# A hybrid decoder layer on eight cores: most weights used as fp32 where they land, stationary blocks in the compression, a half-row first normalisation, and own slots for the v rows, added by TensorE

### What is the reference?

```python
proj = h @ w_in[l]                                     # x: 512 x 1024
q, kc, vc, kslc, vslc, kwin, vwin, gates, z = jnp.split(proj, splits, axis=-1)
k_cmp = compress(kv(kc), cmp_pe_k[l], cmp_k_w1[l], cmp_k_w2[l])
v_cmp = compress(kv(vc), cmp_pe_v[l], cmp_v_w1[l], cmp_v_w2[l])
...
nsa_out = (g[:, :, 0] * o_cmp + g[:, :, 1] * o_slc + g[:, :, 2] * o_win).reshape(B, T, NSA_WIDTH)
pool_out = pool_mixer(z, pool_w[l], pool_scale[l])
mix = jnp.concatenate([nsa_out, pool_out], axis=-1) @ w_out[l]
h = layer_norm(ALPHA * h + mix, ln1_g[l], ln1_b[l])
ffn = peer(h, peer_wq[l], peer_subkeys[l], peer_u[l], peer_v[l])
h = layer_norm(ALPHA * h + ffn, ln2_g[l], ln2_b[l])

def compress(k_raw, pe, w1, w2):    # 31 windows of 32 tokens, 16 apart
    blocks = k_raw[:, idx] + pe[None, None, :, None, :]
    flat = blocks.transpose(0, 3, 1, 2, 4).reshape(B, G, n_cmp, CMP_BLOCK * dh)
    return jax.nn.gelu(flat @ w1, approximate=False) @ w2

def peer(h, wq, subkeys, u, v):     # 8 heads, the 16 best of 16384 experts each
    ...
    act = jax.nn.gelu(jnp.einsum('cd,chkd->chk', xc, u[ec]).astype(jnp.float32), approximate=False)
    return jnp.einsum('chk,chkd->cd', (gc * act).astype(xc.dtype), v[ec])
```

### Which lines change?

The changed kernel is rewritten around one idea: only the 6 units of the key and value projections (kc, vc, kslc, kwin and two of v) are split into fp16 parts. All other weights, 40 units, are used as fp32 by one matmul where they land. They go into two new buffers `wa` and `wb` of 8 units each, and into `ab[:, 8:16]`, without slots to wait for in most cases. In particular:

- The queries, z, the output projection and the expert queries are fp32 matmuls with a 64-column stationary operand (own tokens), the two 64-row halves of a bank taking different columns of the weights. z's halo has a group of four 32-column ones.
- Compression: the windows are the stationary operand (64 columns: 2 groups x 32 windows, the last ones holding the positions), and 256 columns of `w1` stream; even and odd token pairs go to the two halves of a bank. A matmul with a 0/1 matrix `fold` adds the halves. It stands after the scores and values, ahead of all transposes.
- First normalisation: partition p holds the left 512 columns of token p, partition 64 + p the right ones; statistics of halves are combined by a matmul with `pair`. `h` is then transposed back from `hT` into PSUM and copied.
- Expert rounds: u tiles keep `ab`, v tiles get `wb` and `wa`. A u tile waits for the dot of the round before, a v tile for PE's add of the round before. PE adds all 16 v tiles; DVE adds none. ACT makes 16 diagonals a round. The first v gather waits for all four expert queries, which lie in `wb` and `wa`. In the last round two fp32 matmuls of 512 columns follow each of ten tiles, in place of five fp16 ones after each of five tiles.
- The bias skew and the moves of the compression's inputs are issued by POOL instead of SP, and all expert queries run ahead of the rounds.

```diff
-    c1 = sb("c1", [P, 8, 2 * D], F16)
-    c2 = sb("c2", [P, 8, 2 * D], F16)
-    c3 = sb("c3", [P, 8, 2 * D], F16)
+    wa = sb("wa", [P, 8, D])
+    wb = sb("wb", [P, 8, D])
+    kvw = sb("kvw", [P, N_SPLIT, 2 * D], F16)
...
+        for n in range(4):
+            sp.dma_start(wa[:, n], units[U_Q + n]).then_inc(q_in, 16)
+        for n in range(U_V, N_SPLIT):
+            load_split(n)
+        for n in range(8):
+            sp.dma_start(wb[:, n], units[U_W1 + n]).then_inc(w1_in[n // 4], 16)
+        for n in range(4):
+            sp.dma_start(wa[:, 4 + n], units[U_Z + n]).then_inc(z_in, 16)
...
+        sp.wait_ge(lo_done, N_SPLIT)
+        for n in range(6):
+            sp.dma_start(w_out_t[:, n], units[U_OUT + n]).then_inc(out_in[n // 4], 16)
...
+        sp.wait_ge(l1_done, 2)
+        for n in range(8):
+            sp.dma_start(wb[:, n], units[U_WQ + n]).then_inc(wq_in[n // GROUP_UNITS], 16)
+        sp.wait_ge(z_ps, 2)
+        for n in range(8):
+            sp.dma_start(wa[:, n], units[U_WQ + 8 + n]).then_inc(wq_in[2 + n // GROUP_UNITS], 16)
...
-                    x = cmp_in[:, kv, :, i:i + CMP_STRIDE // 2 * (HID_COLS - 1) + 1:CMP_STRIDE // 2]
...
-                    done = mm(ps.rearrange("p (a n) -> p a n", a=2), w_hi, x, start=i == 0, stop=last)
-                    if not last:
-                        mm(ps[:, 0:HID_COLS], w_lo, x[:, 0], start=False, stop=False)
+            for i in range(PAIRS):
+                done = mm(bank[L1_BANKS[kv]][rows(i % 2), 0:256], cmp_x[:, kv].rearrange("p g n i -> p (g n) i")[:, :, i],
+                          wb[:, 4 * kv + i // 4, (i % 4) * CMP_HIDDEN:(i % 4 + 1) * CMP_HIDDEN],
+                          start=i < 2, stop=i >= PAIRS - 2)
...
+        def project(n):
+            for half in range(2):
+                done = mm(bank[OUT_BANK][rows(half)], mix[:, WOUT_CHUNKS[n]], w_out_t[:, n, cols(half)],
+                          start=n == 0, stop=n == KC - 1)
...
+                    for half in range(2):
+                        done = mm(bank[PQ_BANK][rows(half), 0:256], hT[:, c, 0:OWN],
+                                  wq_t(i, c)[:, half * 256:(half + 1) * 256], start=m == 0 and top == 0,
+                                  stop=m == 3 and top == 1)
...
-            add_rows(i)
...
-                    if table == 1:
-                        pool.wait_ge(dot_done, TOPK * i + k + 1)
-                    elif i >= 1:
-                        pool.wait_ge(*used(i - 1, k))
+        def gather_u(i, k):
+            if k % 8 == 0:
+                pool.wait_ge(top_done, 2 * i + k // 8 + 1)
+            if i >= 1:
+                pool.wait_ge(dot_done, TOPK * (i - 1) + k + 1)
...
+        def gather_v(i, k):
+            if i >= 1:
+                pool.wait_ge(v_added, TOPK * (i - 1) + k + 1)
...
+            if i == 0:
+
+                pool.wait_ge(qp_ps, HG)
...
-                if i == HG - 1 and TOPK // 4 <= k < TOPK - 2:
-
-                    warm(KEEP_WARM[0], hT16[:, 0].rearrange("p a t -> p (a t)"),
-                         hT16[:, 0:4].rearrange("p c a t -> p (c a t)"))
+                if i == HG - 1 and 4 <= k < TOPK - 2:
+                    warm(WARM_ROW, hT[:, 0], hT[:, 0:4].rearrange("p c t -> p (c t)"))
```

More of the change, by code:

```diff
@@ L330, in cmp_bank, with cols, parts, v_row @@
-    def cmp_bank(tile):
-        at = (tile % 2) * CMP_COLS
-        return bank[CMP_BANKS[tile // 2]][:, at:at + CMP_COLS]
+    def cols(half):
+        return slice(half * HALF, (half + 1) * HALF)
+    def parts(n):
+        return kvw[:, n, 0:D], kvw[:, n, D:2 * D]
+    def v_row(k):
+        return wb[:, k] if k < 8 else wa[:, k - 8]
+    def wq_t(i, c):
+        where = wb if i < 2 else wa
+        return where[:, (i % 2) * GROUP_UNITS + c // 2, (c % 2) * 512:(c % 2) * 512 + 512]
+    def cmp_source(kv, g, odd):
+        two = bank[(U_KC, U_VC)[kv]][rows(g)].rearrange("p (n i o) -> p n i o", i=CMP_STRIDE // 2, o=2)
+        return two[:, :, :, odd]
@@ L335, in layer, with cmp_pieces @@
+    def cmp_pieces(kv, g):
+        for odd in range(2):
+            src = cmp_source(kv, g, odd)
+            dst = cmp_x[rows(g), kv, g] if odd == g else cmp_stage[rows(g), kv]
+            for late in range(2):
+                eight = slice(late * 8, late * 8 + 8)
+                yield dst[:, 0:N_CMP, eight], src[:, late:late + N_CMP]
     block = ctx.enter_context(nc.Block())
@@ L408, in _ @@
[L408 to L416 removed]
+        sp.dma_start(pe_t[:], pe_pads).then_inc(pe_in, 16)
@@ L576, in gate_exp @@
+        for i in range(1, HG):
+            query(i)
         def gate_exp(i):
@@ new lines, in _ @@
+        low(U_V)
+        low(U_V + 1)
+        dve.wait_ge(gates_exp, 1)
+        nc.vector.tensor_scalar(sig[:], sig[:], 1.0, None, ALU.add)
+        dve.drain()
+        nc.vector.reciprocal(sig[:], sig[:])
+        dve.drain()
+        dve.wait_ge(small_in, 16 * 4)
+        for half in range(2):
+            nc.vector.tensor_copy(gsel[rows(half)], sig[rows(half), :, half::2].rearrange("p b i -> p i b"))
+        dve.drain()
+        nc.vector.tensor_scalar(gsel[:, :, 0], gsel[:, :, 0], row_ok_t[:], None, ALU.mult)
@@ new lines, in _ @@
+        nc.vector.tensor_copy(
+            zp[:, :, OWN:],
+            bank[ZT_BANK][:, 256:384].rearrange("p (g t) -> p g t", g=PG)[:, :, HALO:]).then_inc(zT_evac, 1)
+        copy_pT(5)
+        copy_pT(7)
+        dve.wait_ge(sc_done, 1)
+        dve.nop(nofuse=True)
+        for tile in range(TILES):
+            nc.vector.tensor_tensor_reduce(
+                out=neg_xc[:, tile, 0:N_CMP], in0=cmp_scores(tile),
+                in1=bias[:, tile, CMP_BLOCK - 1::CMP_STRIDE][:, 0:N_CMP], scale=-1.0, scalar=HIGHEST,
+                op0=ALU.add, op1=ALU.min, accum_out=neg_max_c[:, tile:tile + 1])
@@ L1129, in values @@
[L1129 to L1137 removed]
+        pe.wait_ge(q_in, 64)
@@ new lines, in _ @@
+        query(0)
+        pe.wait_ge(subk_in, 16)
+        similarities(0)
+        for half in range(2):
+            for c in range(4 * half, 4 * half + 4):
+                done = nc.tensor.transpose(bank[H_BANKS[half]][:, (c % 4) * P:(c % 4 + 1) * P], hT[:, c], ident[:])
+            done.then_inc(h_ps, 1)
+        query(1)
+        similarities(1)
+        query(2)
+        pe.wait_ge(res2_done, 2)
+        similarities(2)
+        query(3)
+        pe.wait_ge(top_done, 2)
+        similarities(3)
```

1364 lines of the change are left out of this document (551 added, 813 removed).

### Where does the old version spend its time?

The page is one execution under the profiler, slowest core; times in us unless marked ns, Lnnn a source line. Parts: engine busy times, 40 slices in busy tenths (PEclk is TensorE's granted clock), DMA queues, the critical chain, the costliest instruction groups (busy, mean ns, idle before and its releaser), DMA issues.

```text
span 369.2 us, 3392 instructions; the slowest of 8 cores (354.4 to 369.2 us)
## 1 busy us (share of the span) xinstructions
PE 211.5 (57%) x979; PEld 96.8 (26%) x979; DVE 255.9 (69%) x494; ACT 97.6 (26%) x184; POOL 207.4 (56%) x174
## 2 busy tenths in 40 slices
PE   7799389899996699200077530655900552003881
PEld 2245156576864244100011120110400110001120
DVE  3584588726677857988888777873767888775244
ACT  4574567710363319300210020300110310004000
POOL 0000000895148932887777888787888448888700
PEclk9999898855798855555566855555555566555987
DMA  7999999710597731989999999999999989999941
GB/s 173 298 251 237 340 363 294 287 59 0 175 348 185 274 109 15 308 267 318 306 368 414 316 323 332 328 327 309 349 324 338 320 297 280 320 334 324 325 151 28
DMA packets 30689, 98.87 MB, mean 268 GB/s; under 512 B 4261, under 2 KB 5541, under 8 KB 30670
## 3 DMA queue, kind: packets, MB, share of 16 engines
q0 software_dynamic: 18448, 67.12, 55.3%
q1 hardware_dynamic: 12222, 31.53, 27.6%
HBM read 98.09 MB, written 0.28 MB: 266 GB/s over the span
## 4 chain that ended last, share of the span: by engine, by line
DMA 31%; PE 23%; DVE 19%; POOL 12%; issue 7%; SPq 2%; ACT 2%; DVEq 2%; POOLq 1%
POOL ab L1038 12%; DMA ab<-in_v,own 11%; DMA ab<-in_u,own 10%; DMA ab<-in_units 7%; DVE c L905 7%; PE bank L1124 4%; DVE c L615 4%; PE bank L1348 4%; DMA ab<-in_xT 2%; PE bank L1126 2%; PE bank L1177 2%; PE bank L1170 1%; SPq L346 1%; ACT c L590 1%; PE bank L1048 1%
## 5 line engine op out<-in xcount | busy, mean ns | idle before, releaser
L1348 PE MATMUL bank<-ab,c 128*64 128x512 f32 x132 | 54.8, 941 | 122.1 <-ACT c L590 99.8
L1038 POOL DMA_INDIRECT ab<-in_u,own x64 | 81.2, 1268 | 38.3 <-issue 18.0
L905 DVE CUSTOM_DVE_ANT_0 c<-ab,cmp_in 128x1024 f32<-128x1024 f32 x64 | 78.4, 1226 | 24.1 <-DMA ab<-in_u,own 14.4
L1038 POOL DMA_INDIRECT ab<-in_v,own x63 | 75.3, 1195 | 19.2 <-issue 18.6
L615 DVE SCALAR_TENSOR_TENSOR c<-ab,c 128x1024 f16<-128x1024 f32 x36 | 48.2, 1366 | 12.0 <-ACT c L426 11.6
L924 DVE SCALAR_TENSOR_TENSOR c<-ab,own,c 128x1024 f32<-128x1024 f32 x30 | 38.5, 1284 | 23.6 <-DMA ab<-in_v,own 20.9
L1348 PEld LDWEIGHTS bank<-ab,c 128*64 128x64 f32 x132 | 10.5, 188 | 161.1 <-ACT c L590 101.6
L426 ACT ACTIVATE c<-ab 128x1024 f16<-128x1024 f32 x36 | 37.1, 1052 | 16.9 <-DMA ab<-in_units 16.9
L979 POOL TENSOR_TENSOR win_a<-zp 128x316 f32<-128x316 f32 x1 | 0.7, 712 | 63.8 <-DMA iota_t<-in_iota 63.8
L583 ACT ACTIVATE own<-own 128x16 f32<-128x16 f32 x4 | 0.9, 216 | 95.6 <-DVEq L907 95.6
L1124 PE MATMUL bank<-cmp_in,c 128*128 128x130 f16 x64 | 22.5, 411 | 0.0
(11 more groups left out here) (204 smaller groups left out, 376.1 us busy)
## 6 DMA issues: line engine op xcount, KB each, us to landing
ab<-in_units SPq DMA_DIRECT2D x44, 512.0 KB, 10.2
ab<-in_xT SPq DMA_DIRECT2D x8, 256.0 KB, 7.4
ab<-in_v,own POOLq DMA_INDIRECT x65, 10.0
ab<-in_units SPq DMA_DIRECT2D x4, 256.0 KB, 6.0
bias<-bias_line SPq DMA_DIRECT2D x2, 512.0 KB, 13.6
bias<-in_ln SPq DMA_DIRECT2D x2, 512.0 KB, 7.1
ab<-in_u,own POOLq DMA_INDIRECT x64
own<-in_xown SPq DMA_DIRECT2D x1, 576.0 KB, 10.7
```

The costliest lines, as they stand in the source:

```text
L905: nc.vector.tensor_tensor_reduce(out=junk, in0=ab[:, k], in1=h, scale=1.0, scalar=0.0, op0=ALU.mult, op1=ALU.add, accum_out=dot[:, i, k:k ...
L1038: pool.indirect_dma_start(out=ab[:, k], out_offset=None, in_=(u, v)[table], in_offset=bass.IndirectOffsetOnAxis(ap=expert[:, i, k:k + 1], ...
L1348: done = mm(bank[FFN_BANK][rows(half)], diag[:, (n - 1) % DIAGS], ab[:, k, cols], start=n == 1, stop=(i, k) == LAST)
```

### What were the times without the change?

| | |
|---|---|
| time, median of 3 runs | 374.55 us (374.0 to 376.44) |
| span of the profiled execution, slowest core (6) | 369.2 us |
| spans of the 8 cores in it | 354.4 to 369.2 us |
| busy: PE, DVE, POOL, ACT | 211.5, 255.9, 207.4, 97.6 us |
| moved by DMA | 98.87 MB: 67.12 by POOL's queue, 31.53 by SP's |
| chain that ended last | DMA 31%, PE 23%, DVE 19%, POOL 12%, issue 7% |

### What was expected?

A chain of many engines bounds the kernel up to the first gather, then the gathers' DMA. Terms: 117 + 186 + 39.5 + 7.9 = 350.4, with 5.35 making 356 us, 5% faster; range 343 to 371.

### What happened to the run time?

The kernel now needs 3.7% less time.

The changed kernel takes 359.56 us (median of 4 runs, 355.21 to 364.08) where the kernel before takes 374.27 beside it (371.88 to 376.44). The ratio is 0.963, 95% interval 0.954 to 0.972: faster by 4%. Repeated on another chip it was 0.965 (0.958 to 0.972). The profiled execution is the 364.08 one, its slowest core, 7, has a span of 362.0; cores 0 and 7 stood out in it, so I compare means over the eight cores as well as core 7. Executions fall into a fast and a slow state: the ratios are those of fast ones, while this profile is of a slow one, so experiment 11, whose profile is of a fast one, is set beside it where the cause is argued.

What follows compares the result with a forecast made beforehand.

Steps and rivals of the forecast that it cites:

- from span to time: Added at the end: the run's median of 374.55 us stood 5.35 above the slowest core's span of 369.2.
- The first part: Chain of many engines up to the first gather, which was to move from 144.3 to 117 us, 27 gained.
- The halo: Part of z in the first part: 32 narrow matmuls, between 4 and 8.3 us, taken as 5.
- the cold rival (393): Fp32 stretch from compression to query runs at the low clock, ending slower than before: +37 us, 393; chance 0.08.
- the partly cold one: First part: a cold stretch of 10 to 15 us, or halves that don't overlap: 362 to 369 us; chance 0.17.
- first gather at 112 to 123: Sign of being right: the slowest core's first gather comes at 112 to 123 us.
- The skew: Bias skew, issued on POOL's queue at 33 to 35 us; scores wait for it until 44, bounds 38 and 49.
- the mark that I had named as wrong: Sign of being wrong: DVE's first score waiting for the skew beyond 49 us.
- The second part: First gather to the end of the last u tile's work, 112 tiles bound by DMA: 186 us, bounds 178 and 190.
- Hot costs nothing: First v gather waits for all four queries, about 140 us, 151 cold: hot no cost, cold up to 8.
- The end: After the last u tile PE has 16 v tiles and 20 useless matmuls: 39.5 us against 27.8 before.
- the useless matmuls do not bind: Rival: the last round's end is that of DMA, 25.5 + 5 + 2, about -7 us: 349; chance 0.08.

Runs made afterwards that it cites:

- experiment 11: The changed kernel as it is, run again beside others on one chip: 358.79 us, ratio 0.965 to the kernel before.
- Experiment 7: Changed kernel without the last round's useless matmuls, SP holding back the second half of the compression's weights until the bias skew landed: 340.95 us, ratio 0.922.
- experiment 6: Changed kernel without the last round's useless matmuls, v tiles again in the 16 slots of the u tiles: 343.04 us, ratio 0.925.
- experiment 1: Changed kernel without the 20 useless matmuls in the last round: 342.08 us, ratio 0.928 to the kernel before.
- experiment 5: Changed kernel without the last round's useless matmuls; compression, q and z do one 64-column half first instead of alternating: 344.96 us, ratio 0.930.

### Why was the prediction right, and where it was not?

The time, 359.56, stands 3.6 above the 356 forecast and inside 343 to 371; faster by over 1% held, and so did the mechanism: a shorter first part moves the gathers forward, and a longer end takes some of it back. That the number came so near is in part luck. Two of the three large terms were mis-sized in opposite directions, and partly cancelled, and a fourth term, the 5.35 us from span to time, helped. For the slowest cores of two profiled executions:

| us | forecast | measured, core 7 | experiment 11, core 6 |
|---|---|---|---|
| first gather | 117 | 108.95 | 110.6 |
| to the last dot | 186 | 206.2 | 200.2 |
| to PE's end | 39.5 | 38.7 | 39.9 |
| final normalisation | 7.9 | 8.2 | 8.2 |
| from span to time | 5.35 | 2.1 | 1.9 |

- **From span to time: 2, not 5.35.** I had taken the median of the kernel before less the span of one execution. In every execution on record the time is 1.7 to 2.9 us over the span of its slowest core, so some 3 of the 5.35 were the distance between that execution and the median. The sum of spans, 350.4, was 8.5 short of experiment 11's 358.9, and this term hid 3.4 of it.
- **The first part: -35, not -27.** The mechanism held and the prices were too high. The largest is the transposes: I put 8 groups at 1.04, 8.3 us, having read the row of 8 instructions in 1.04 us as 4 matmuls. An fp32 transpose has one record, so that row was 8 of them, 0.13 each, and the 32 here took 3.9 (two rows like that at 73.37). Compression 7.2 us for 8.6, z 3.6 for 4.3: a pair of halves is 0.45 where I took 0.54. The halo's 32 narrow matmuls are 1.96 where I took 5 and allowed 4 as the least, since I had bounded them by 128-column rows that ran one after the other, and four 32-column groups in turns cost 0.24 for four. The output projection ended 5 us ahead (93.6 for 98.6), the normalisation took 5.8 for 7, query to first gather 9.6 for 11.4. Clock 1.00 in 60 to 67 and 80 to 100 on core 7 as forecast, so the cold rival (393) had no part in it; experiment 11's 0.81 to 0.87 in 67 to 80 is a little of the partly cold one. The sign "first gather at 112 to 123" failed on the low side.
- **The skew was outside its bounds.** I allowed 38 to 49 and took 44; DVE's first score came at 51.4, on the mark that I had named as wrong. The write's return took 6.2 us and the skew stood behind weight loads for its 12.5. The step that failed is the landing: a small part of the 13.6 us of before if it shared the queues, I had said, and it took 12.5. PE was free for the compression at 60.0 instead of 53; while it waited its clock fell, to 0.50 in 52 to 56 us. Experiment 7 shows 4 us of it on the first part's path. Without this miss the first part would have been further off still.
- **The second part: 186 was too short.** This is the term with the largest miss, 20 us on core 7 and 14 in experiment 11. I had taken 3 us off the 189.3 of before; the mean went from 190.8 to 194.4. What I struck off was POOL's waiting behind DVE's adds, and that frees nothing: DMA stands at 0.99 in the rounds before and after, and with own slots or without (experiment 6) the same 193 us pass. On core 7 another 7 us are the hole at 135 to 145. "Hot costs nothing" was my line on the first v gather; what came was ACT's standstill, which no row of mine named as a risk. The term's count failed as well: I had 112 tiles land ahead of the last dot. By the rate and length of the stretch, with 0.524 MB a tile, DMA had moved 115 by then on core 6 before, 122 on core 7 (the row 108.90 to 315) and 121.5 on core 6 of experiment 11 (its row); in the mean of the eight cores 115.6 before and 118.2 now. So these cores were not served more slowly, more v tiles of the last round had come in ahead of the last dot, and fewer were left for the tail. Why v tiles get ahead stays open; their own slots are not it (118.0 without them in experiment 6, 118.2 with them in experiment 1). The rule of the Trainium skill (HBM Reference, Specifications (TRN2)) of about 358 GB/s for each core of a pair would have made it shorter yet; 324 and 325 GB/s over 150 us at a DMA share of 1.00 (experiments 1 and 6) don't agree with it for eight cores that gather.
- **The end: 39.5 forecast, 38.7 on core 7, 38.7 to 39.9 on all.** This term held in its mechanism and its size. A useless matmul is 0.96 (2.92 less 1.01, halved) for 0.9, the warming up 1.2 us for 2. One statement in it fell: I had the last landing 9 us ahead of PE's end, and DMA was at 0.13 already 29 us ahead of it. Hence the rival "the useless matmuls do not bind" was priced at -7 from 25.5 us of landing, and taking them out gave -17.5, by the ratios -13. The tiles land sooner than their number times 1.59 behind the last dot, because 3 to 10 of the 16 have landed before DVE takes it, and even without the useless matmuls it is PE that is still at work when DMA has run dry (experiment 1).
- The Trainium skill (FP8 and Floating Point Precision, TensorE Precision Notes) has true fp32 go through the array in four passes. An fp16 matmul of 512 columns takes 0.215 us from start to start here (L856 to L858, core 7 at 30 us), so four passes are an estimated 0.86 us, and 0.43 for two halves of 256 in turns. The rows have 0.96 and 0.45, so the trace agrees to some 10%; out of turns a pair takes 0.70 to 0.79 (experiment 5).

### What carries over to other kernels?

A matmul that only keeps the clock up is priced in its new form when the work around it changes: in fp16 beside a waiting PE it was free, in fp32 beside a PE with all the tiles it cost 13 to 16 us, and the tiles alone held the clock at 1.00. Fp32 weights without splitting were cheap on TensorE here, where halves of the columns alternate. Before a row is turned into a price, find out how many records one instruction leaves: a transpose and a matmul of the same shape differed. And a rest between a run's time and a profile's span is taken from the same execution. Where a transfer sits behind a queue of loads, bound its landing by the depth of that queue, and count on nothing from buffers while DMA is at 1.00.
